# Zero rows under the first attention's scores, and moved conditioning parts in the state-space block

**Trace summary.** The page is one execution under the profiler, slowest core; times in us unless marked ns, Lnnn a source line. Parts: engine busy times, 40 slices in busy tenths (PEclk is TensorE's granted clock), DMA queues, the critical chain, the costliest instruction groups (busy, mean ns, idle before and its releaser), DMA issues. The chain is left out here.

```text
span 1069.5 us, 23470 instructions
## 1 busy us (share of the span) xinstructions
PE 922.9 (86%) x9454; PEld 638.8 (60%) x9454; DVE 569.1 (53%) x1276; ACT 353.7 (33%) x778; POOL 233.5 (22%) x294
## 2 busy tenths in 40 slices
PE   4798888899998888999949665796899999999994
PEld 0686576756666555655528653695756665665652
DVE  7843444556655887777765074335533333333335
ACT  1443532423433322222234065233423232222322
POOL 3000000013323322333303042000034334343320
PEclk9897999999999998999988787798999999999998
DMA  9957389869999999999988988997579999999970
GB/s 360 370 231 266 150 334 412 310 265 400 407 407 402 407 410 389 359 401 406 408 359 279 325 341 348 349 348 311 233 284 373 397 394 381 400 373 394 395 274 40
DMA packets 112017, 366.02 MB, mean 342 GB/s; under 512 B 37532, under 2 KB 50432, under 8 KB 88488
## 3 DMA queue, kind: packets, MB, share of 16 engines
q1 hardware_dynamic: 70168, 314.59, 74.9%
q0 software_dynamic: 28208, 26.44, 7.7%
q10 hardware_dynamic: 13536, 23.50, 5.8%
HBM read 467.75 MB, written 21.36 MB: 457 GB/s over the span
## 5 line engine op out<-in xcount | busy, mean ns | idle before, releaser
L2119 DVE TENSOR_TENSOR moe_y_low<-PS,moe_y_high 128x512 fp32r<-128x512 f32 x112 | 76.1, 689 | 93.4 <-ACT moe_y_high L1946 91.8
L1946 ACT ACTIVATE moe_y_high<-PS 128x512 fp32r<-128x512 f32 x112 | 66.9, 597 | 167.5 <-PE PS L2303 167.4
L2174 PE MATMUL PS<-moe_slots,moe_x_high 128*128 128x256 f32 x448 | 115.1, 295 | 5.5 <-DVE G L2067 1.5
L2174 PE MATMUL PS<-moe_slots,moe_x_low 128*128 128x256 f32 x448 | 109.5, 282 | 0.0
L2211 PE MATMUL PS<-moe_y_high,moe_slotsT 128*128 128x512 f32 x224 | 95.9, 428 | 2.9 <-DVE moe_y_low L2119 2.9
L2174 PEld LDWEIGHTS PS<-moe_slots,moe_x_high 128*128 128x128 f32 x448 | 85.1, 190 | 21.7 <-issue 14.8
L2211 PE MATMUL PS<-moe_y_low,moe_slotsT 128*128 128x512 f32 x224 | 90.8, 405 | 0.0
L1930 POOL DMA_INDIRECT raw<-in_exp_gate_up,moe_extra_rows x41 | 41.6, 1014 | 216.9 <-PE PS L2254 205.6
L2174 PEld LDWEIGHTS PS<-moe_slots,moe_x_low 128*128 128x128 f32 x448 | 85.4, 191 | 0.0
L1930 POOL DMA_INDIRECT moe_tile<-in_exp_gate_up,moe_extra_rows x40 | 40.3, 1008 | 150.5 <-DVE moe_extra_sources L2099 131.4
L1930 POOL DMA_INDIRECT raw<-in_exp_w_down,moe_extra_rows x41 | 41.2, 1006 | 141.7 <-PE PS L2303 86.1
(11 more groups left out here) (562 smaller groups left out, 2014.4 us busy)
## 6 DMA issues: line engine op xcount, KB each, us to landing
raw<-in_exp_gate_up SPq DMA_DIRECT2D x55, 1024.0 KB
moe_tile<-in_exp_gate_up SPq DMA_DIRECT2D x52, 1024.0 KB
raw<-in_exp_w_down SPq DMA_DIRECT2D x55, 512.0 KB
moe_tile<-in_exp_w_down SPq DMA_DIRECT2D x52, 512.0 KB
moe_tiles_ahead<-in_exp_gate_up SPq DMA_DIRECT2D x21, 1024.0 KB
part_slices<-in_ada_w SPq DMA_DIRECT2D x30, 512.0 KB, 3.8
G<-in_ada_w SPq DMA_DIRECT2D x26, 512.0 KB, 10.6
moe_tiles_ahead<-in_exp_w_down SPq DMA_DIRECT2D x21, 512.0 KB
```

What stands on the lines that cost most here:

```text
L1946: copy = lambda o, i: act.activation(o, i, ACT.Copy)
L2119: tt(Yl[:, at], PS[:, h, :], Yh[:, at].bitcast(F32), ALU.subtract).then_inc(s["y_low"], 1)
L2174: mm = pe.matmul(out, x[:, r, 2 * c + j, :], S[p % 2][:, r, :], start=(r == 0 and h == 0), stop=(r == 1 and h == 1), skip_group_check=True)
```

**Timings so far.**

| what | value |
|---|---|
| time, median of 3 runs | 1068.8 us (1064.1 to 1069.17) |
| the profiled execution: its time, its span | 1071.32 us, 1069.5 us |
| busy share of PE, DVE, ACT, POOL | 86%, 53%, 33%, 22% |
| mean granted clock of TensorE | 0.938 |
| granted clock at 77.5 to 80.0, 80.0 to 82.0, 82.0 to 85.7, 85.7 to 87.6 us | 1.00, 0.57, 0.50, 0.50 |
| granted clock at 121.3 to 126.9 us | 1.00 |
| granted clock at 654 to 657, 657 to 661, 661 to 668 us | 0.50, 0.98, 1.00 |
| granted clock at 676 to 684, 684 to 688, 688 to 692 us | 0.50, 0.52, 1.00 |
| PE busy in 800 to 1000 us (the second mixture of experts) | 200.00 of 200 us |

**Reference program.**

```python
s_win = jnp.einsum("bnqhgd,bnkhd->bnhgqk", q_b, k_b).astype(jnp.float32) * scale      # d = 64
q_m = jnp.concatenate([q_nope, q_rope], axis=-1)[:, :, :, None, :]                    # 64 + 32
...
u = (h @ w_in).astype(jnp.float32)
y_f, h_f = s5_scan(u_g, h0_fwd, ...)
y_b, h_b = s5_scan(u_g, h0_bwd, ..., True)
y = (y_f + y_b).reshape(bsz, n_tok, S5_WIDTH) + d * u
z = jax.nn.gelu(y).astype(w_out.dtype) @ w_out
z_val, z_gate = jnp.split(z, 2, axis=-1)
return z_val * jax.nn.sigmoid(z_gate), h_f, h_b
```

**Change tried.** The first attention's scores contract 96 rows in place of 64: GpSimd fills rows 64 to 95 of `QT` and of two heads of `KT` with zeros first, and TensorE waits for that. In the state-space block part 1 moves from its place ahead of the state products to behind the turned outputs (into PSUM bank 3), and 18 transposes of the identity, whose result nobody reads, stand in its place, released when 13 of the 16 state columns are copied. Part 2 moves from ahead of `w_out` to ahead of its third block. The SyncE queue and ACT issue the slices, the weight blocks and the rows' evacuations in the matching order: the three weight blocks 1 to 3 go ahead of part 2's slices, blocks 4 and 5 ahead of its bias.

```diff
--- before.py
+++ after.py
@@ -1025,10 +1025,11 @@
                 m_turn, m_t = sem("m_turned"), [sem("m_turned_act"), sem("m_turned_dve")]
                 kfill = sem("k_rope_filled")
                 proj_v = proj
-                atA = Attend("attA", QT, lambda h, s, n: KT[0:HD, h // GRP, s:s + n, :],
+                padded = sem("a_rows_padded")
+                atA = Attend("attA", QT, lambda h, s, n: KT[0:QK, h // GRP, s:s + n, :],
                              lambda h, s: (proj[:, s, A_V + h // GRP * HD:A_V + (h // GRP + 1) * HD] if s < 2
                                            else kcv[:, 1, h // GRP * HD:(h // GRP + 1) * HD]),
-                             HD, SC_A, sink[:, :], merged, 0, (Pb, PT))
+                             QK, SC_A, sink[:, :], merged, 0, (Pb, PT))
                 atM = Attend("attM", QT, lambda h, s, n: KT[0:QK, h, s:s + n, :], lambda h, s: VM[:, s, h, :],
                              QK, SC_M, None, merged, H * HD, (Pb, PT))
 
@@ -1142,6 +1143,11 @@
                         sp.wait_ge(r_stored, 32 * 3)
                         part_columns(sp, 2, ffn0_columns)
                         sp.wait_ge(s_out, n_out[0])
+
+                    @block.gpsimd
+                    def _(pool):
+                        pool.memset(KT[HD:QK, 0:KV, :, :], 0.0).then_inc(padded, 1)
+                        pool.memset(QT[HD:QK, :, :, :], 0.0).then_inc(padded, 1)
 
                     @block.scalar
                     def _(act):
@@ -1227,6 +1233,7 @@
                             mm.then_inc(a_turn, 1)
                         pe.wait_ge(a_t[0], 3)
                         pe.wait_ge(a_t[1], 3)
+                        pe.wait_ge(padded, 2)
                         atA.tensor(pe)
 
                         pe.wait_ge(rmsed, 4)
@@ -1619,7 +1626,7 @@
         class LateParts:
 
             POINTS = ((0, 8), (8, 16), (16, 24), (24, 32))
-            BANKS = ((4, 0), (5, 0), (3, 256), (2, 0))
+            BANKS = ((4, 0), (3, 0), (3, 256), (2, 0))
 
             def __init__(self, scope, states, inside, tail):
                 mem = G[:, :, :, :].rearrange("p a r d -> p (a r d)")
@@ -2450,30 +2457,28 @@
                         sp.wait_ge(in_mm, 1)
                         parts.load(sp, 12, 16)
                         parts.store(sp, 0)
-                        parts.load(sp, 16, 20)
                         for j in range(1, RING):
                             sp.wait_ge(y_mm, 3 * j + 3)
                             w_out.load(sp, j)
-                            if j == 1:
-                                parts.load(sp, 20, 24)
+                        parts.load(sp, 16, 24)
                         sp.wait_ge(parts.stored, 32)
                         part_gate(sp, 6, gate_landed[1][0], norm.gate)
+                        for b in (4, 5):
+                            w_out.load_after(sp, b)
                         parts.load_bias(sp, 2)
                         parts.store(sp, 1)
                         sp.wait_ge(end_s, 1)
                         for i in range(2):
                             store(sp, ssm_out[0, 0][:, i, :, :].rearrange("d g p -> g d p"), HSt[i * G5:(i + 1) * G5, :].rearrange("g (d p) -> g d p", d=2))
                         parts.columns(sp, 1)
-                        w_out.load_after(sp, 4)
+                        w_out.load_after(sp, 6)
                         sp.wait_ge(parts.used, parts.after(23))
                         norm.sync(sp)
-                        w_out.load_after(sp, 5)
                         parts.load_bias(sp, 3)
                         parts.load(sp, 24, 28)
-                        w_out.load_after(sp, 6)
+                        w_out.load_after(sp, 7)
                         sp.wait_ge(y_mm, NAT)
                         parts.load(sp, 28, 32)
-                        w_out.load_after(sp, 7)
                         parts.store(sp, 2)
                         for j in range(RING):
                             sp.wait_ge(w_out.lo, 5 + j)
@@ -2541,7 +2546,9 @@
                                 mm = pe.matmul(y_at(a, q).rearrange("p (s c) -> p s c", s=CH), U[:, a, q, :], inside_matrix(a, q), start=(a % 4 == 0),
                                                stop=False, skip_group_check=True)
                         mm.then_inc(in_mm, 1)
-                        parts.tensor(pe, 1)
+                        pe.wait_ge(xn_ready, 2 * NC5 - 6)
+                        for n in range(18):
+                            pe.transpose(PS[:, 6, n % 4 * P:n % 4 * P + P], ident, ident)
                         pe.wait_ge(ends, 1)
                         pe.transpose(PS[:, 7, 0:P], HS[:, :], ident).then_inc(end_t, 1)
                         pe.wait_ge(xn_ready, 2 * NC5)
@@ -2563,13 +2570,15 @@
                                 mm = pe.transpose(PS[:, 4 + 2 * half + s // 4, s % 4 * P:(s % 4 + 1) * P], V2[:, s, half * P:(half + 1) * P], ident)
                             mm.then_inc(yt_mm, 1)
                         w_out.order = (0, 2, 4, 6, 1, 3, 5, 7)
-                        parts.tensor(pe, 2)
+                        parts.tensor(pe, 1)
 
                         def between(pe, b):
                             if b == 0:
                                 pe.wait_ge(g_lo, 1)
-                            if b == 7:
-                                pe.wait_ge(parts.ready, 3)
+                            if b == 2:
+                                parts.tensor(pe, 2)
+                            if b >= 6:
+                                pe.wait_ge(parts.ready, b - 4)
                         w_out.pe_before = between
                         w_out.pe_half = lambda pe, b, r: pe.wait_ge(g_lo, 2) if b == 0 and r == 0 else None
                         w_out.tensor(pe)
@@ -2608,7 +2617,6 @@
                                 copy(columns[lo:lo + 64, :, at], src[lo:lo + 64, :]).then_inc(xn_ready, 1)
                             if j == 10:
                                 parts.scalar(act, 0)
-                        parts.scalar(act, 1)
                         act.wait_ge(end_t, 1)
                         copy(HSt[:, :], PS[:, 7, 0:P]).then_inc(end_s, 1)
                         for b in (0, 2):
@@ -2622,7 +2630,8 @@
                             for q in range(4):
                                 act.activation(Gf[:, 2 * q + half, :].rearrange("p (n s) -> p s n", s=CH), turned[:, :, q, :],
                                                ACT.Gelu_apprx_tanh).then_inc(gelu, 1)
-                        w_out.act_between = lambda act, b: parts.scalar(act, 2) if b == 2 else None
+                        parts.scalar(act, 1)
+                        w_out.act_between = lambda act, b: parts.scalar(act, 2) if b == 3 else None
                         w_out.scalar(act, 1)
                         act.wait_ge(w_out.mm, 16)
                         act.wait_ge(g_lo, 2)
```

**Forecast.** Both places were taken as bound by TensorE's order: 4.5 us from the first attention and 12.4 from the state-space block, sum 16.9, less about 1 lost downstream, gave 1053 us, range 1048 to 1060.

**Outcome.** New time over old: 0.9914, so faster.

| | before | after |
|---|---|---|
| time, median of 6 runs | 1068.99 us (1064.1 to 1071.72) | 1059.38 us (1055.15 to 1065.56) |
| ratio, 95% interval | | 0.9914 [0.9889, 0.994] |
| the profiled execution: span, mean clock | 1069.5 us, 0.938 | 1057.5 us, 0.948 |

By the ratio the kernel after takes 9.2 us less [6.4 to 11.9]. The two profiled executions lie 12.0 us apart, but 2.5 us of that stand ahead of the first score, where the instructions are the same (it starts at 77.57 us before and 75.04 after), so stretches are compared here by their distance from an event inside the kernel.

A forecast was written before the change was run, and what follows sets the result against it.

The forecast's parts named there:

- The mechanism named for the state-space block: State-space block: part 2 no longer holds the output projection, which would end near 719 against 731.4 before.
- the step on the zero rows: First attention: 32 score matmuls padded to 96 rows behave like the second attention's; 4.5 of 5.1 us counted.
- The stop at the third block: Output projection: part 2's slices or bias queue behind weight blocks, 12 us more; with clock unchanged, 1068 us (within half a per cent: 0.07).
- The earlier state products: State-space block: state products start near 652.6 instead of 661.0, no longer behind part 1's wait for slices: 8.4 us.
- The state-space sum: From the ready states to the output projection's end: projection through near 719, against 731.4 before, 12.4 us.
- The stretch from the state products to the projection: State-space block: state products, turns and part 1 (about 4.5 us, slices landed) end near 666.5.
- The inside of the projection: Output projection: eight blocks of 5.75 us at full clock, 46 us; part 2 inside 4.5 us; bias wait 2 us.
- Downstream: Second mixture of experts: TensorE never idles there, so time won ahead of it stays won, less about 1 us.
- The allowance of 1 us: Behind the two changed places: about 1 us of the summed 16.9 us gain lost again.

**Why the prediction had the direction right and the size too large.**

The prediction was 1053 us, 16 us less than before; the kernel took 1059.38 us, 9.2 us less by the ratio [6.4 to 11.9]. It came out faster, as forecast, and inside the range of 1048 to 1060 us, near its upper end. The mechanism named for the state-space block was right: part 2 of the conditioning no longer holds the output projection. The sizes were too large, and the step on the zero rows rested on a reading that did not hold.

**The main cause.** The gain comes from moving part 2 of the conditioning (eight slices of `ada_w`, then one matmul that adds a bias) inside the output projection, so that two of its eight blocks (11.7 us: the first matmul at 664.8, part 2 at 676.5) run while part 2's slices and bias are still on their way. With part 2 alone put back ahead of the projection, and everything else as changed, the kernel took 1072.99 us: all of the gain is gone, and it is 0.4% slower than before. TensorE then waits 5.31 and 1.39 us for slices and 5.43 us for a bias of 4 KB. The transfers keep the changed order there, with weight blocks requested ahead of the slices and of the bias; so this shows that the gain needs part 2 inside the projection, and not how fast a kernel with part 2 ahead of it could be. Whether part 2 inside would do without the move of part 1 was not tried. The stop at the third block, which the prediction feared at 12 us, was 2.55 us.

**The earlier state products were not a gain by themselves.** The forecast that the products that turn states into outputs would start about 0.4 us behind ACT's last copy of state columns, 8.4 us earlier, was met (0.5 and 8.3). But in the kernel with part 2 put back they start as early, and the projection starts 37.6 us behind the copy, later than before (30.7). Time taken from one wait went into the next.

**The state-space sum was about twice what was measured.** It forecast 12.4 us; the change without the zero rows measured 6.0 us less [3.6 to 8.3]. From the last copy to the end of the projection the trace before has 79.2 us, the one after 73.4, and that of the kernel without the zero rows 71.2. Two terms were mis-sized:

- The stretch from the state products to the projection was taken at full clock, 14.3 us behind the last copy; it was 18.5. The products take 11.8 us in place of 7.1: 2.4 us of the difference are two standstills (0.43 and 1.96 us) with no wait that the profile shows, and 2.3 us are the clock. The clock had fallen to 0.50 in the 14 us in which TensorE waited for the scan, and before the change it was part 1 that stood there and brought it up again. The 18 transposes put in its place ran 4.10 us at 0.50 and left the clock there; without them the kernel took 1058.72 us, the same. With 18 matmuls in their place the first products ran at full clock. These matmuls ran at 0.50 for 5.86 us before the clock rose, longer than the transposes lasted, so this run does not part the kind of instruction from the length of the stretch; but in the kernel before the clock was up some 4 us behind the start of part 1's first 16 matmuls, which took 3.64 us. The Trainium skill points to the kind in "TensorE: Matmul & The Clock Gate", Part 4: the full clock does not engage for transposes, which do not count as busy in the way that matmuls do. The trace agrees as far as raising the clock goes, with those 4.10 us. Transposes that follow matmuls at full clock did run at 1.00 (16 in 2.01 us).
- The inside of the projection was taken as 52.5 us (eight blocks of 46, 4.5 for part 2, 2 of waiting); it was 54.9. The wait was 2.55 us, and 1.8 us behind its end the clock fell for 3.4 us, which costs 1.5 us in the six blocks behind: they take 36.3 us, and 34.8 in the kernel without the zero rows, where the clock stayed up after a wait of 1.45 us.

Curing the first of these alone does not bring it back: with the 18 matmuls in the kernel without the zero rows, and so with the products at full clock, the projection started 15.7 us behind the last copy in place of 18.9, but it ended at 71.3 in place of 71.2, since the wait for the bias grew from 1.45 to 3.34 us and the clock fell behind it. The bias is a 4 KB transfer that comes in behind megabytes: in the kernel after, five weight blocks of 1 MB and eight slices of 512 KB were requested in the 18.4 us ahead of it, the DMA engines are busy from 664 to 680 us (mean share 0.97 to 1.04), and the share is 0.05 in 682 to 684, when the bias is in. SyncE's timeline, its request before and after:

```profile
668.60 0.35 SPq L1649 DMA_DIRECT2D late_part_bias<-in_ada_b  x1
```

```profile
669.84 0.33 SPq L1656 DMA_DIRECT2D late_part_bias<-in_ada_b  x1
```

The matmul that needs it starts 13.1 us later before (681.75) and 12.9 later after (682.73). Before, that wait ended 29.5 us behind the last copy with all eight blocks still to come; after, it ends at 36.4 with six: 6.9 us later, 11.7 us of work less. The rest, about 1 us, is the bias matmul (1.22 us before, 0.69 after) and fewer matmuls at half the clock behind it.

**The step on the zero rows rested on a coincidence.** The prediction read that the clock falls in the 64-row scores (8.05 us) and stays up in the 96-row ones (5.48 us), and put 4.5 us on it. Three executions with 64 rows, of kernels that leave the zeros out, took 5.48, 5.48 and 5.47 us, with the clock at 1.00. So 64 rows do not force the clock down; in the profile of before it fell early, in the others only behind the scores. From the first score to the transposes behind the conditioning part these three took 14.3, 14.3 and 15.2 us, and the four executions with 96 rows 14.4 to 14.8 us: where the clock stays up in the scores, the zeros win nothing there. Only the profile of before has 17.8.

In the kernel after, 1.7 us were lost again in the second attention, where the conditioning part took 4.48 us in place of 2.80, with the same idle times ahead of it. Two of the three executions with 64 rows lost nearly as much there (4.38 and 4.32 us), so this does not come from the zeros. And the prediction took time won in the first attention as kept, on the strength of the second mixture of experts, which comes much later. In the profile of the kernel with the zero rows alone, 3.0 us were won up to the first transposes, and from the first score to the last copy of state columns it was 574.8 us against 574.7 before.

The zero rows alone measured 2.5 us less [0.6 to 4.4], so the 4.5 us lie just outside that interval; the sign came out as forecast, but not for the reason given, and that is luck. Where these 2.5 us come from stays open. It fits that the early fall of the clock comes in some of the executions with 64 rows and in fewer with 96, but four profiles of each, with one such fall, do not show it.

**Downstream** the prediction held: the second mixture of experts took 338.1 us from the sigmoids to the end before and 337.8 after. The allowance of 1 us was not needed.

**What to carry to other kernels.**

Before moving work out of a wait, ask what the next wait is and when what it needs was requested: here a start 8 us earlier was worth nothing until the projection could run its first blocks without part 2. Put work that waits for data behind work that does not. Look at the smallest operand too: 4 KB behind megabytes took 13 us here, and requesting it first is worth a trial, which was not made. A difference of clock between two places in one trace is no proof that their instructions cause it: look at the same instructions in a second execution.

**What the runs showed of the hardware that was not expected.**

- TensorE's clock in the same instructions differs between executions: 32 score matmuls of 64 rows took 8.05 us once and 5.5 us three times; the conditioning part in the second attention, with waits of 1.09 and 1.48 us ahead of it, took 2.80 us in three executions and 4.3 to 4.5 us in five.
- Behind 14 us of idle time 4.10 us of transposes did not raise the clock, and it took another 3.5 us of matmuls; in a run of 18 matmuls of the same operands, which need 7.06 us, it rose 5.86 us behind the first. With neither in their place it rose some 4 us behind the first state product.
- TensorE stood still for 1.96 us among the last state products with no wait that the profile shows. With the weight transfers requested later this was gone, and with 18 matmuls in place of the transposes too, though the transfers were requested as early; a stop of 0.80 us came with a DMA share of 0.00. The cause stays open.
